# Gate bias in three buffers from SyncE's queue, and modulation rows stored one chunk later by GpSimd

**Profile.** How to read it: one execution, slowest core, us unless ns; L and a number is a source line. 1 busy time by engine, 2 the same in 40 slices (tenths; PEclk the granted TensorE clock), 3 DMA queues, 4 the chain that set the end, 5 groups by cost and what they waited for, 6 DMA issues and landing times.

```text
span 851.9 us, 11091 instructions
## 1 busy us (share of the span) xinstructions
PE 769.6 (90%) x4311; PEld 411.3 (48%) x4311; DVE 280.2 (33%) x614; ACT 148.3 (17%) x262; POOL 39.3 (5%) x60
## 2 busy tenths in 40 slices
PE   3899999988999998999999886989999998989874
PEld 2587486443554444955534342554555352533432
DVE  3121656853621539532222121222221221212016
ACT  1133232110312012301111010111121110111103
POOL 0000032323010000000000000000000000000000
PEclk9999999999999999999999998999999999989998
DMA  9975244656675288989899999999999999999981
GB/s 333 389 244 192 104 147 168 230 199 227 231 272 208 102 307 334 385 336 422 337 422 419 422 421 420 422 420 420 421 421 420 421 421 420 422 420 420 421 338 50
DMA packets 66132, 279.56 MB, mean 328 GB/s; under 512 B 6896, under 2 KB 8960, under 8 KB 41248
## 3 DMA queue, kind: packets, MB, share of 16 engines
q1 hardware_dynamic: 62592, 272.20, 80.2%
q0 software_dynamic: 1856, 4.79, 1.7%
q10 hardware_dynamic: 1632, 1.87, 0.7%
HBM read 277.23 MB, written 1.61 MB: 327 GB/s over the span
## 4 chain that ended last, share of the span: by engine, by line
PE 57%; DMA 25%; issue 7%; DVE 3%; SPq 2%; POOL 2%; ACT 2%; PEld 1%; PEldq 1%; DVEq 0%; ACTq 0%; POOLq 0%
PE bank L1908 18%; DMA up_homes<-in_w_exp_up 12%; DMA up_extra<-in_w_exp_up 9%; PE bank L1646 9%; PE bank L1939 5%; PE bank L1639 5%; PE bank L1891 3%; PE bank L1785 3%; PE bank L1959 3%; POOL lev_k L776 2%; PE bank L1607 2%; PE bank L1812 2%; DMA up_homes<-in_w_ada 1%; DMA up_homes<-in_w_sh_up 1%; PE bank L1591 1%
## 5 line engine op out<-in xcount | busy, mean ns | idle before, releaser
L1908 PE MATMUL bank<-up_homes,x_g 128*32 128x512 f32 (+2 forms) x1072 | 201.7, 620 | 24.8 <-DMA up_extra<-in_w_exp_up 13.8
L1908 PEld LDWEIGHTS bank<-up_homes,x_g 128*32 128x32 f32 (+2 forms) x1072 | 61.5, 122 | 123.4 <-issue 122.2
L1646 PE MATMUL bank<-up_homes,down_homes 128*128 128x512 f32 x256 | 112.5, 594 | 1.7 <-issue 1.7
L1939 PE MATMUL bank<-down_homes,hid_t 128*32 128x512 f32 (+2 forms) x584 | 91.0, 595 | 1.4 <-DMA down_homes<-in_w_exp_down 0.7
L1908 PE MATMUL bank<-up_extra,x_g 128*32 128x512 f32 (+1 forms) x288 | 85.2, 636 | 4.2 <-DMA up_homes<-in_w_exp_up 4.2
L1646 PEld LDWEIGHTS bank<-up_homes,down_homes 128*128 128x128 f32 x256 | 47.6, 190 | 61.5 <-issue 61.5
L1466 DVE TENSOR_TENSOR y_lo<-bank,y_hi 128x512 fp32r<-128x512 f32 x52 | 33.8, 686 | 104.0 <-ACT y_hi L989 104.0
L1456 DVE SCALAR_TENSOR_TENSOR hid<-silu_g,slot_gate,bank 128x256 f32<-128x256 f32 x26 | 12.5, 480 | 164.9 <-ACT silu_g L994 164.9
L1639 PE MATMUL bank<-down_homes,up_homes 128*128 128x256 f32 x224 | 49.3, 380 | 0.6 <-issue 0.6
L1959 PE MATMUL bank<-y_hi,put_back 128*128 128x512 f32 x108 | 44.6, 413 | 5.2 <-DVE y_lo L1466 3.4
L1939 PEld LDWEIGHTS bank<-down_homes,hid_t 128*32 128x32 f32 (+2 forms) x584 | 25.2, 115 | 47.6 <-issue 47.6
(11 more groups left out here) (278 smaller groups left out, 821.0 us busy)
## 6 DMA issues: line engine op xcount, KB each, us to landing
up_homes<-in_w_exp_gate SPq DMA_DIRECT2D x53, 1024.0 KB, 21.4
up_homes<-in_w_exp_up SPq DMA_DIRECT2D x53, 1024.0 KB, 23.8
down_homes<-in_w_exp_down SPq DMA_DIRECT2D x53, 1024.0 KB, 24.2
up_homes<-in_w_ada SPq DMA_DIRECT2D x12, 2048.0 KB, 9.4
up_homes<-in_w_in SPq DMA_DIRECT2D x12, 2048.0 KB, 9.3
up_extra<-in_w_exp_gate SPq DMA_DIRECT2D x11, 1024.0 KB, 22.0
up_extra<-in_w_exp_up SPq DMA_DIRECT2D x11, 1024.0 KB, 25.8
down_extra<-in_w_exp_down SPq DMA_DIRECT2D x11, 1024.0 KB, 24.2
```

The source lines that it names most:

```text
L1646: ins = mm(out[:, :], h_t[:, k, tok(h)], w[:, k, :], start=k == 0, stop=k == KD - 1)
L1908: yield mm(gu_bank[slots, :].rearrange("p (b n) -> p b n", b=2), x_g[:, k, st * QUAD + slots.start:st * QUAD + slots.stop], w[i][:, k], st ...
L1939: yield mm(y_bank[h][slots, :], hid_t[:, f, slots], w[i][:, f * D + h * BANK:f * D + (h + 1) * BANK], start=f == 0, stop=f == 1, **where)
```

**Old kernel.**

| | us |
|---|---|
| median of 3 runs (lowest, highest) | 852.85 (852.65, 854.67) |
| span of the profiled execution | 851.9 |
| TensorE busy | 769.6 (90%) |
| VectorE busy | 280.2 (33%) |
| ScalarE busy | 148.3 (17%) |
| GpSimd busy | 39.3 (5%) |
| hardware queue q1 (SyncE) | 272.20 MB, 80.2% of 16 engines |
| software queue q0 (GpSimd) | 4.79 MB, 1.7% |

**Reference program.**

```python
mod = silu(cond) @ w_ada + b_ada
sh1, sc1, g1, sh2, sc2, g2 = split(mod, 6)
h = layer_norm(x) * (1 + sc1) + sh1
u = h @ w_in                       # 6400 columns, the last 3072 are ugate
a = hgrn2(...); f = fourier(...); cv = short_conv(...)
gates = sigmoid(ugate + b_gate).reshape(T, 3, D)
merged = gates[0]*(a @ w_proj_hgrn) + gates[1]*(f @ w_proj_fourier) + gates[2]*(cv @ w_proj_conv)
x = layer_norm(ALPHA * x + g1 * (merged @ w_out), ln1_g, ln1_b)
h = layer_norm(x) * (1 + sc2) + sh2
x = layer_norm(ALPHA * x + g2 * moe(h), ln2_g, ln2_b)
```

**Patch.** The gate bias gets three buffers and is asked for by SyncE, right behind the weight chunk that it belongs to; from the fourth chunk on SyncE first waits until VectorE has read the buffer's last content. GpSimd no longer asks for it. GpSimd stores a modulation row not at its own `w_ada` product but at the next one (the last of the stretch after the loop), and the two spreads of stored rows move by one place too.

```diff
+GATE_ROWS = 3
-        b_gate_sb = mix("b_gate_sb", [P, BANK])
+        b_gate_sb = mix("b_gate_sb", [P, GATE_ROWS, BANK])
-        b_gate_in = sem("b_gate_in")
+        b_gate_in = [sem(f"b_gate_in{n}") for n in range(GATE_ROWS)]
...
+            def gate_bias(n):
+
+                if n >= GATE_ROWS:
+                    sp.wait_ge(*evacuated(("in", 7 + n - GATE_ROWS, 1)))
+                sp.dma_start(b_gate_sb[:, n % GATE_ROWS, :], row(b_gate[0, n * BANK:(n + 1) * BANK])).then_inc(b_gate_in[n % GATE_ROWS], 16)
+
...
                 weights(n, chunk)
+                if chunk[0] == "in" and chunk[1] >= 7:
+                    gate_bias(chunk[1] - 7)
...
                 elif at[0] == "ada":
+                    if late:
+                        store_row(late - 1)
+                    if late == 3:
+                        spread(0, mod_a)
+                    if late == 5:
+                        spread(1, mod_b)
                     next_bias(late)
-                    store_row(late)
-                    if late == 2:
-                        spread(0, mod_a)
-                    if late == 4:
-                        spread(1, mod_b)
                     late += 1
-                elif at[1] >= 7 and at[2] == 0:
-                    if at[1] > 7:
-                        pool.wait_ge(*evacuated(("in", at[1] - 1, 1)))
-                    c = at[1] - 7
-                    nc.gpsimd.dma_start(b_gate_sb[:, :], row(b_gate[0, c * BANK:(c + 1) * BANK])).then_inc(b_gate_in, 16)
+            store_row(late - 1)
             pool.wait_ge(merged_ready, 2 * G)
...
-                    dve.wait_ge(b_gate_in, 16 * (c - 6))
-                    nc.vector.tensor_tensor(gates[:, g, b, h * BANK:(h + 1) * BANK], rotating(at)[:, :], b_gate_sb[:, :],
+                    n = c - 7
+                    dve.wait_ge(b_gate_in[n % GATE_ROWS], 16 * (n // GATE_ROWS + 1))
+                    nc.vector.tensor_tensor(gates[:, g, b, h * BANK:(h + 1) * BANK], rotating(at)[:, :], b_gate_sb[:, n % GATE_ROWS, :],
                                             ALU.add).then_inc(evacuated(at)[0], 1)
```

**Outcome.** The kernel now needs 1.1% less time.

The changed kernel took 843.85 us (median of 4 runs, 842.67 to 845.31), against 853.76 us for the kernel before in the same series (852.85 us ahead of the prediction). The ratio is 0.9891, with a 95% interval of 0.9868 to 0.9914: faster by 1.1%, or 7.3 to 11.3 us of 853.76. The prediction had said 848.3 us, between 845.5 and 851.5.

The account below looks back on a forecast made before the run. TensorE was taken to set the pace, stopping only for GpSimd's `lev_k`: 5.32 - 1.04 = 4.3 us, with some tenths 4.5 us. So 852.85 - 4.5 = 848.3 us, between 845.5 and 851.5.

Parts of the forecast that it names:

- The store as the cause: GpSimd stands 84.7 us at its modulation-row store, so the `lev_k` products behind start late; one chunk later the row is finished.
- The bias: VectorE idles 39.7 us for the gate bias, not counted; three buffers and the first queue land it ahead of need.
- The size: TensorE's four stops for `lev_k`, 5.32 us, less 1.04 us that stays, plus some tenths from unlisted stops: 4.5 us gained.
- The pass to the end: Behind the mixer, expert loads start by its progress, so the stage moves forward whole and passes the 4.5 us on.
- The way to end slower: Six bias loads (4.1 us) delay weight chunks, freed stops become VectorE waits: 857 us; chance 0.05 for slower by over 0.3%.

**Why the prediction was right in its mechanism and short in its size.**

**What made the kernel faster.** In its program GpSimd stored each modulation row ahead of the key products of the scan, and so stood waiting for VectorE's sum of that row while the keys' inputs lay ready; TensorE then waited for the keys. With the store alone put one chunk later the kernel took 845.01 us, ratio 0.9894 to the kernel before; with both parts it took 843.85 us, ratio 0.9891; with the three bias buffers alone, 854.99 us, ratio 1.0012. The gain is the store's, with the spreads of the stored rows that move along with it.

Three timelines of the kernel before show the wait, of ScalarE, VectorE and GpSimd:

```profile
162.87 0.63 ACT L921 ACTIVATE lev_e<-lev_e 128x512 f32<-128x512 f32 x1 [3.13 <-DVE tmp L1199]
...
166.12 0.63 ACT L921 ACTIVATE lev_e<-lev_e 128x512 f32<-128x512 f32 x1 [2.10 <-DVE tmp L1199]
```

```profile
168.62 2.13 DVE L1141 TENSOR_TENSOR mod_row<-bank,mod_row 2x512 f32<-2x512 f32 x3
```

```profile
171.04 0.52 POOL L750 DMA_DIRECT2D mod_dram<-mod_row  x1 [9.39 <-DVE mod_row L1141]
171.57 2.77 POOL L776 TENSOR_TENSOR lev_k<-up_homes,lev_e 128x256 f32<-128x256 f32 x4
```

The exponentials for the two sets of keys were done at 163.50 and 166.75 us; GpSimd began their four products at 171.57, 8.07 and 4.82 us later, right behind the store that waited for the row sum of 168.62 to 170.75. The Trainium skill says in "TensorE: Matmul & The Clock Gate", section "Architectural detail: the array is 16× 32×32, not 1× 128×128", that VectorE and ScalarE take their work strictly first in, first out, and GpSimd so for each of its cores; these rows agree, as keys with ready inputs stayed behind a store that waited. After the change the two pairs of products begin at 161.44 and 165.36 us, and the store of the row follows at 174.02 without a wait:

```profile
161.44 1.89 POOL L785 TENSOR_TENSOR lev_k<-up_homes,lev_e 128x256 f32<-128x256 f32 x2 [3.11 <-ACT lev_e L927]
165.36 1.85 POOL L785 TENSOR_TENSOR lev_k<-up_homes,lev_e 128x256 f32<-128x256 f32 x2 [2.03 <-ACT lev_e L927]
...
174.02 0.56 POOL L759 DMA_DIRECT2D mod_dram<-mod_row  x1
```

**The store as the cause: right.** The prediction named the store in program order as what makes the keys late. The trace and the run with the store alone show it. The row was summed when GpSimd arrived at the first two stores, as the prediction had it; at the four later ones GpSimd still waited, 2.35 to 23.45 us, but behind the last key product. One spread belongs to the cause as well: before the change it stood for 1.09 us, from 193.27 us, between a store and the keys that ended the longest stop (2.59 us). No run tells what the spread alone is worth.

**The bias: right that the long wait was not to be counted, wrong to list the buffers as a part of the cure.** The prediction left VectorE's 39.7 us of waiting for the bias out of the sum, and with that wait taken away alone the kernel didn't get faster: VectorE then waited 45.5 us for TensorE's gate products (11.0 us before). The prediction listed the bias buffers as one of two parts that free the engines from each other, but beside the moved store they gave only 0.21 us in the stretch (58.01 against 57.80 us). Nor did the wait lie beside TensorE's work with room to spare: with each bias loaded twice the kernel took 860.42 us, 8.1 us more than before by the medians; VectorE's first addition of the bias there came 3.79 us later, and TensorE's next stop grew by 3.73 us. (Of the growth in that kernel's profile nearly half, 3.71 of 7.97 us, was products at a lower granted clock.)

Two chains of nearly equal length went through the store: one through keys, score products and gate product (21.72 us, from 160.77 to 182.49 us), the other through keys, bias load and the addition of the bias (21.90 us, from 156.53 to 178.43 us). TensorE needs 19.27 us for the same period in the trace after. Taking the bias from the second chain leaves the first closed: with the bias part alone TensorE's stops added up to the same (7.73 us idle against 7.77). Moving the store opens both.

**The size: the step that failed.** The prediction's sum of stops was too small. It took four stops of TensorE of 5.32 us together, kept 0.26 us of each, added "some tenths" for stops it hadn't listed and came to 4.5 us. A period here runs from the first product of one chunk of `w_in` that gives gates to the first of the next; in each TensorE computes two score products that stand together (double) and one that stands alone (single). Over the three periods from the first product of chunk 7 to that of chunk 10 the traces give 65.34 - 57.80 = 7.54 us (length, then TensorE's busy time; before, then after):

```profile
143.91:209.25 65.34, 57.57 (x217) 27.18 (x217) 39.26 (x71) 9.20 (x16) 18.53 (x27) 1.00 0.63 222
```

```profile
142.87:200.67 57.80, 56.15 (x216) 27.20 (x217) 39.24 (x74) 9.20 (x16) 17.72 (x22) 1.00 0.70 252
```

That is 6.12 us of idle time (7.77 to 1.65) and 1.42 us of busy time. The difference from the prediction lies in three terms:

- What stays: 0.26 us stays only at the single score products, two of the four. At the two double ones nothing stays. That makes 5.32 - 0.52 = 4.80 us instead of 4.3.
- The stops not listed: 0.40, 0.23, 0.23 and 0.46 us, together 1.32 us instead of 0.2. Sum so far 6.12 us, the idle time.
- What a stop costs beside its idle time: two score products with a stop between them took 1.13 + 0.23 + 1.13 = 2.49 us; as one group after the change they take 1.95 us, so 0.31 us beside the 0.23 idle. And the group starts 0.16 us before the product ahead of it ends by the profile's model (149.82 against 142.87 + 7.11 = 149.98). That is 0.47 us in each of three periods, 1.4 us, the busy time, and makes 7.5 us. The prediction had no such term.

The stops not listed, before:

```profile
151.42 1.13 PE L1662 MATMUL bank<-lev_q,lev_k 128*128 128x128 f32 x8 [0.40 <-POOL lev_k L776]
152.77 1.13 PE L1662 MATMUL bank<-lev_q,lev_k 128*128 128x128 f32 x8 [0.23 <-POOL lev_k L776]
...
174.49 1.13 PE L1662 MATMUL bank<-lev_q,lev_k 128*128 128x128 f32 x8 [0.23 <-POOL lev_k L776]
...
197.74 1.13 PE L1662 MATMUL bank<-lev_q,lev_k 128*128 128x128 f32 x8 [0.46 <-POOL lev_k L776]
```

The first double group after, with the product ahead of it:

```profile
142.87 7.11 PE L1653 MATMUL bank<-up_homes,down_homes 128*128 128x512 f32 x16 [0.29 <-issue]
149.82 1.95 PE L1669 MATMUL bank<-lev_q,lev_k 128*128 128x128 f32 x16
```

With 7.54 us in place of 4.5 the prediction's own sum gives 852.85 - 7.54 = 845.3 us; the last 1.5 us to the measured 843.85 are open (next paragraph). A simpler reading avoids the sum of stops: the periods before (20.64, 21.91 and 22.79 us) less the period of TensorE without stops for keys. The trace before has that too: from 198.71 to 216.19 us TensorE runs two gate products with a single score product and a modulation row between them and waits for no key, 17.48 us, and a double score product without a stop took 1.78 us there (131.55 to 133.33). That makes 19.26 us, against 19.27 measured after the change, and 65.34 - 3 x 19.26 = 7.6 us.

**The pass to the end: right.** The gain was to reach the end in full. Of the 9.0 us between the two profiled spans, 1.04 us stood already at the first product of chunk 7, ahead of what the change acts on, 7.54 us came in the three periods, and 0.4 us behind them. The run with the store alone had only 0.15 us of such a lead, 58.01 us in the three periods (7.33 us less than before), and a median 7.3 us below the kernel before. So some 7.5 us are the change's. Where the rest of the 9.9 us between the medians comes from no run shows; it is of the size by which these kernels differ from run to run (842.67 to 845.31 us after, 852.65 to 859.95 us before in the same series).

**The way to end slower: did not come.** The prediction had priced bias loads that delay weight chunks at 857 us. In the trace after, TensorE waits for no weight chunk between 100 and 300 us: with the bias loads in the weight queue the three periods are 19.27, 19.27 and 19.26 us, and with the bias in GpSimd's queue and the store moved 19.27, 19.47 and 19.27 us.

**What to carry to other kernels.**

An instruction that waits, on an engine that works in order, holds up all that stands behind it: look at what was ready while the engine stood, and move the waiting instruction to where its wait is already over; here one store moved by one chunk gave 0.9894 by itself. Price such a cut by the period, that of the closed chain less that of the engine that should set the pace: here that gives 7.6 us from the trace before alone, where 7.54 came, and adding up the listed stops gave 4.5. Look also for a second chain that the same instruction closes. A stop that shrinks in one place may come back in another as long as the chain stays closed: with the bias part alone 0.53 and 0.72 us fell to 0.26, and 1.48 and 2.59 rose to 1.75 and 3.05. The largest idle time of another engine (39.7 us here) may be worth nothing alone.

**What the runs showed of the hardware that wasn't expected.**

A VectorE instruction was held up for as long as GpSimd multiplied keys. In the kernel before, the first two instructions of the convolution's taps took 3.55 us together, from 149.50 to 153.05 us, while GpSimd's four key products ran from 149.63 to 152.63; after the change, with no key products at that time, they took 0.62 us. Rows of the tile `conv_h`, before and then after (duration ns min/median/max, first and last start):

```profile
L1236 DVE TENSOR_SCALAR conv_h<-conv_z,conv_wt x2: 342/1812/3282, 149.5 to 152.7; 128x256 f32<-128x256 f32 x2
```

```profile
L1242 DVE TENSOR_SCALAR conv_h<-conv_z,conv_wt x2: 347/350/354, 149.5 to 149.7; 128x256 f32<-128x256 f32 x2
```

One took 3.28 us instead of 0.35. The other two kernels that store ahead of the keys show the same (3.28 us each), and with the store alone moved both instructions took 0.35 us. The Trainium skill's page "SBUF — State Buffer", section "Who interferes with whom", says that `tensor_scalar` can run in a mode in which it needs the ports that VectorE shares with GpSimd, and that of the two engines the later one then blocks fully while the other's instruction runs. The rows fit this, and here the block lasted through four instructions of GpSimd; that this instruction ran in that mode no row shows. In the kernel before it cost no time, since the bias landed only behind it.

Some stops of TensorE cost clock as well, and not by their length alone. Windows of the kernel with the bias part alone (from 174.94 us, one score product after the stop of 1.75 us), of the one with every bias loaded twice (from 165.00 us, behind 4.26 us) and two of the kernel before (from 173.14 us, behind 1.48 us, and from 196.16 us, behind 2.59 us); the third number from the right is the granted clock:

```profile
174.94:184.70 9.76, 9.67 (x24) 4.75 (x24) 2.65 (x7) 1.15 (x2) 2.39 (x3) 0.83 0.03 10
```

```profile
165.00:170.90 5.90, 5.57 (x24) 2.18 (x24) 4.75 (x12) 2.30 (x4) 0.46 (x1) 0.50 0.59 219
```

```profile
173.14:186.40 13.26, 12.08 (x56) 6.07 (x56) 6.80 (x15) 2.30 (x4) 4.13 (x6) 1.00 0.32 92
...
196.16:209.20 13.04, 12.08 (x56) 6.07 (x56) 3.96 (x7) 1.15 (x2) 2.50 (x4) 1.00 0.37 129
```

A clock of 0.50 is the lower of the two levels, 1.2 GHz; 0.83 is a mean over both. Behind the stop of 2.59 us the clock stayed at 1.00, and behind the shorter one of 1.75 us, in another kernel, it fell; what decides it stays open. With the bias part alone a gate product of 16 matmuls took 8.22 us instead of 7.03 after that stop, and TensorE was busy for 60.62 instead of 57.57 us in the three periods. That is why they are 3.01 us longer in this profile than in the kernel before; without it that kernel would have been no faster either, as its idle time is the same.
